# A hybrid recurrent layer on eight cores: a reordered lead, regrouped jobs and a fifth projection bank

### What is the reference?

```python
shift, scale, gate = jnp.split(jax.nn.silu(c) @ w_ada[l] + b_ada[l], 3, axis=-1)
shift_c, scale_c, gate_c = jnp.split(jax.nn.silu(c_ctx) @ w_ada[l] + b_ada[l], 3, axis=-1)
h = rmsnorm(x, norm_w[l]) * (1.0 + scale[:, None]) + shift[:, None]
hc = rmsnorm(xc, norm_w[l]) * (1.0 + scale_c) + shift_c
p = h @ w_in[l]
pc = hc @ (w_in[l, :, :HG_COLS] if last else w_in[l])
...
qc, vc, kcf, gcf, kcb, gcb = hgrn_prep(pc[..., :HG_COLS], lb_f, lb_b)
oc, s_f, s_b = bidir_scan(qc, kcf, kcb, vc, gcf, gcb, s0, s0)
q, v, kf, gf, kb, gb = hgrn_prep(p[..., :HG_COLS], lb_f, lb_b)
o, _, _ = bidir_scan(q, kf, kb, v, gf, gb, s_f, s_b)     # forward and backward, states from the context
y_hg = hgrn_out(o, p[..., 4 * HG_WIDTH:HG_COLS], hg_onorm_w[l], x.dtype)
y_cv = conv_branch(p[..., HG_COLS:], conv_w[l], grid=True)
y = jnp.concatenate([y_hg, y_cv], axis=-1) @ w_out[l]
x = x + gate[:, None] * y
...
return rmsnorm(x, final_norm_w)
```

### What was edited?

The queue of SP in the lead loads an adaLN piece, then a token tile, then a piece, and so on; two small constants and the gate's bias go later. The second block is squared ahead of the first evictions, and scaled before job 0. The first sixteen jobs run blocks 0 and 1 with heads 0 to 3, and then with heads 4 to 7. The preparation of the later blocks has a new order and new job numbers, with squares four jobs ahead of the transposes instead of three. The second gate weight (`wzb`) lies half in `W` and half in `hTp[0]`. In the main stage the ring of projection banks has five members.

```diff
-        preps = [("pre", 3), ("pre", 2), ("own", 3), ("pre", 1), ("own", 2), ("pre", 0), ("own", 1), ("ctx", 0), ("own", 0)]
+        wzb_sb = [W[:, 6 * D:8 * D].bitcast(BF16), hTp[0][:].rearrange("p j t -> p (j t)")]
+        preps = [("pre", 3), ("pre", 2), ("own", 3), ("own", 2), ("pre", 1), ("own", 1), ("pre", 0), ("ctx", 0), ("own", 0)]
...
-                  6: [0, 1, 2, 3], 7: [4, 5], 8: [6, 7, 0, 1]}
+                  6: [0, 1, 2, 3], 7: [4, 5], 8: [6, 7, 8, 9]}
...
-        xT_at = {p: 2 + 4 * (p - 1) if p < 8 else 28 for p in range(1, NPREP)}
-        for p in range(1, NPREP):
-            sq_at[p] = [xT_at[p] - 3 + i // 2 for i in range(prep_tiles[p])]
-        sq_at[7] = [xT_at[7] - 3] * 2
-        sq_at[8] = [25, 25, 27, 27]
+        xT_at = {1: 0, 2: 5, 3: 9, 4: 13, 5: 16, 6: 20, 7: 23, 8: 25}
+        xT_per = {1: 2, 2: 2, 3: 2, 4: 3, 5: 2, 6: 3, 7: 4, 8: 2}
+        sq_at = {p: [xT_at[p] - 4 + i // 2 for i in range(prep_tiles[p])] for p in range(2, NPREP)}
...
-        jobs = [(h, 0, hTp[k % 2], 512, k, True) for k in range(NBP) for h in range(NH)]
+        jobs = [(4 * g + h, 0, hTp[k % 2], 512, k, True) for g in range(2) for k in range(2) for h in range(4)]
+        jobs += [(h, 0, hTp[k % 2], 512, k, True) for k in range(2, NBP) for h in range(NH)]
...
             load_ss(2)
+            load_ss(3)
             load_xt(0)
-            load_ss(3)
+            load_ss(4)
+            load_xt(1)
+            load_ss(5)
             e.dma_start(out=lbl[:].rearrange("p a b c -> p (a b c)"), in_=lbl_d[:, :]).then_inc(S["d_lbl"], 16)
-            e.dma_start(out=onw[:], in_=onw_d[:, :]).then_inc(S["d_misc"], 16)
-            e.dma_start(out=convw[:].rearrange("p a b -> p (a b)"), in_=convw_d[:, :]).then_inc(S["d_misc"], 16)
...
-            load_xt(1)
             load_xt(2)
+            load_ss(6)
             load_xt(3)
-            for c in range(4, KD):
-                load_ss(c)
-            e.dma_start(out=gate_bc[:], in_=badag_d[:, :]).then_inc(S["d_gb"], 16)
-            for xi in range(4, NT):
-                load_xt(xi)
+            load_ss(7)
+            for p in range(1, NPREP):
+                if p == 3:
+                    e.dma_start(out=onw[:], in_=onw_d[:, :]).then_inc(S["d_misc2"], 16)
+                    e.dma_start(out=convw[:].rearrange("p a b -> p (a b)"), in_=convw_d[:, :]).then_inc(S["d_misc2"], 16)
+                    e.wait_ge(S["p_z"], 3)
+                for i in range(prep_tiles[p]):
+                    load_xt(tile0[p] + i)
...
             rstds(0)
+            for i in range(4):
+                squares(1, i)
+            rstds(1)
             e.wait_ge(S["v_mod"], 2)
...
-            for i in range(2):
-                squares(1, i)
...
-            e.wait_ge(S["p_ada"], KD - 4)
+            e.wait_ge(S["p_ada"], KD - 3)
             load_pa(0)
             scale(0)
+            e.wait_ge(S["p_ada"], KD - 1)
+            load_pa(1)
+            scale(1)
             e.wait_ge(S["p_ada"], KD)
-            load_pa(1)
             load_pa(2)
...
-                if n == xT_at[PREP_W] + 5:
+                if n == 24:
                     e.wait_ge(S["p_xT"], KD * (PREP_W + 1))
-                    e.dma_start(out=W[:, 4 * D:8 * D].bitcast(BF16), in_=wzb_d[:, :], max_dma_last_dim=4096).then_inc(S["d_zb"], 16)
+                    e.wait_ge(S["p_z"], n)
+                    e.wait_ge(S["p_v"], n)
+                    for g in range(2):
+                        e.dma_start(out=wzb_sb[g], in_=wzb_d[:, 4 * D * g:4 * D * (g + 1)], max_dma_last_dim=4096).then_inc(S[f"d_zb{g}"], 16)
...
-        PRJ = pb[0:4]
-        KT = pb[4][:, :].bitcast(BF16)
+        PRJ = pb[0:5]
...
             r = ring_at[(kind, i)]
-            if r >= 4:
-                was, idx = ring[r - 4]
+            if r == 4:
+                e.wait_ge(S["v_S"], 1)
+            if r >= 5:
+                was, idx = ring[r - 5]
                 e.wait_ge(S[freed_by[was]], idx + 1)
-            return PRJ[r % 4]
+            return PRJ[r % 5]
...
             def outer_G(n, t):
                 e.wait_ge(S["d_ktG"], 16 * (t + 1))
+                e.wait_ge(S["a_v"], unit_of(t) + 1)
...
         def stageC_sp(e):
             after_stageP(e)
+            e.dma_start(out=gate_bc[:], in_=badag_d[:, :]).then_inc(S["d_gb"], 16)
```

More of the change, by code:

```diff
@@ L56, in build @@
     with ExitStack() as es:
-        names = """d_lbl d_misc d_fw d_c d_ss0 d_ss1 d_ss2 d_ss3 d_ga d_gb d_ktF d_ktG d_x0 d_x1 d_x2 d_x3 d_x4 d_x5 d_x6 d_x7 d_x8 d_x9 d_x10 d_x11 d_sa0 d_sa1 d_sa2 d_sa3
-            d_pa0 d_pa1 d_pa2 d_pa3 d_pa4 d_pa5 d_pa6 d_pa7 d_zb
+        names = """d_lbl d_misc d_misc2 d_fw d_c d_ss0 d_ss1 d_ss2 d_ss3 d_ga d_gb d_ktF d_ktG d_x0 d_x1 d_x2 d_x3 d_x4 d_x5 d_x6 d_x7 d_x8 d_x9 d_x10 d_x11 d_sa0 d_sa1 d_sa2 d_sa3
+            d_pa0 d_pa1 d_pa2 d_pa3 d_pa4 d_pa5 d_pa6 d_pa7 d_zb0 d_zb1
             d_wh0 d_wh1 d_wc0 d_wc1 d_wo0 d_wo1 d_wo2 d_wo3 d_xr0 d_xr1 d_xr2 d_out0 d_out1 d_out2
@@ L106, in build @@
         vt = [W[:, 3332 + 256 * i:3588 + 256 * i].bitcast(BF16).rearrange("p (a b) -> p a b", b=128) for i in range(2)] + [vt2[:]]
-        wzb = W[:, 4 * D:8 * D].bitcast(BF16).rearrange("p (h j c) -> p h j c", h=NH, j=KD)
-        preps = [("pre", 3), ("pre", 2), ("own", 3), ("pre", 1), ("own", 2), ("pre", 0), ("own", 1), ("ctx", 0), ("own", 0)]
+        wzb_sb = [W[:, 6 * D:8 * D].bitcast(BF16), hTp[0][:].rearrange("p j t -> p (j t)")]
+        wzb = [w.rearrange("p (h j c) -> p h j c", h=4, j=KD) for w in wzb_sb]
+        preps = [("pre", 3), ("pre", 2), ("own", 3), ("own", 2), ("pre", 1), ("own", 1), ("pre", 0), ("ctx", 0), ("own", 0)]
         NPREP = len(preps)
@@ L124, in build @@
         last_at = [max([prep_of[y] for y in range(xi) if home[y] == home[xi]], default=-1) for xi in range(NT)]
-        xT_at = {p: 2 + 4 * (p - 1) if p < 8 else 28 for p in range(1, NPREP)}
-        sq_at = {}
-        for p in range(1, NPREP):
-            sq_at[p] = [xT_at[p] - 3 + i // 2 for i in range(prep_tiles[p])]
-        sq_at[7] = [xT_at[7] - 3] * 2
-        sq_at[8] = [25, 25, 27, 27]
+        xT_at = {1: 0, 2: 5, 3: 9, 4: 13, 5: 16, 6: 20, 7: 23, 8: 25}
+        xT_per = {1: 2, 2: 2, 3: 2, 4: 3, 5: 2, 6: 3, 7: 4, 8: 2}
+        sq_at = {p: [xT_at[p] - 4 + i // 2 for i in range(prep_tiles[p])] for p in range(2, NPREP)}
         rstd_at = {p: max(sq_at[p]) for p in sq_at}
@@ L141, in hT_dest @@
             return hTc[:, j, :] if kind == "ctx" else hTp[(NBP - 1 - b) % 2][:, j, :]
-        jobs = [(h, 0, hTp[k % 2], 512, k, True) for k in range(NBP) for h in range(NH)]
+        jobs = [(4 * g + h, 0, hTp[k % 2], 512, k, True) for g in range(2) for k in range(2) for h in range(4)]
+        jobs += [(h, 0, hTp[k % 2], 512, k, True) for k in range(2, NBP) for h in range(NH)]
+        job_of = {(h, k): n for n, (h, d, hT, N, k, own) in enumerate(jobs)}
         for h in range(NH):
@@ L158, in xT_groups @@
             for p in range(1, NPREP):
-                per = 4 if preps[p][0] == "ctx" else 2
-                out += [(p, j) for j in range(KD) if xT_at[p] + j // per == n]
+                out += [(p, j) for j in range(KD) if xT_at[p] + j // xT_per[p] == n]
             return out
@@ L296, in stageP_pe @@
                     e.wait_ge(S["v_ev"], 4 * NPREP)
-                    e.wait_ge(S["d_zb"], 16)
+                if d == 1 and h % 4 == 0:
+                    e.wait_ge(S[f"d_zb{h // 4}"], 16)
                 if n >= 2:
@@ L302, in stageP_pe @@
                         e.wait_ge(S["a_ev" if j % 2 == 0 else "v_ev"], j // 2 + 1)
-                    mm = e.matmul(pb[n % 2][:, 0:N], lhsT=wpa[:, h, 0, j, :] if d == 0 else wzb[:, h, j, :], rhs=hT[:, j, 0:N],
+                    mm = e.matmul(pb[n % 2][:, 0:N], lhsT=wpa[:, h, 0, j, :] if d == 0 else wzb[h // 4][:, h % 4, j, :], rhs=hT[:, j, 0:N],
                                   start=(j == 0), stop=(j == KD - 1))
@@ L380, in stageP_act @@
                         evict(p, j, pb[6])
-                for p in range(1, NPREP):
+                for p in range(2, NPREP):
                     for x in range(prep_tiles[p]):
@@ L414, in scan @@
                     if 0 < k:
-                        e.wait_ge(S["g_cy"], NH * (k - 1) + h + 1)
+                        e.wait_ge(S["g_cy"], job_of[(h, k - 1)] + 1)
                     e.tensor_tensor_scan(out=Ep[n % 2][:, 0:N][:, ::-1], data0=fp[n % 2][:, 514 - N:514][:, ::-1], data1=ones512[:, 0:N],
@@ L429, in stageP_dve @@
                 e.tensor_copy(out=mrow[:, g * 512:(g + 1) * 512], in_=pb[2 + g][0:2, :]).then_inc(S["v_row"], 1)
-            e.wait_ge(S["d_misc"], 64)
+            e.wait_ge(S["d_misc"], 32)
             e.wait_ge(S["p_mT"], 1)
@@ L601, in bank_of @@
         def bank_of(kind, i):
-            return PRJ[ring_at[(kind, i)] % 4]
+            return PRJ[ring_at[(kind, i)] % 5]
         def take_bank(e, kind, i):
             r = ring_at[(kind, i)]
-            if r >= 4:
-                was, idx = ring[r - 4]
```

(7 more changed lines are left out.)

### What does the profiler show before the change?

One profiled execution on the slowest core, in us unless ns is written; L12 is line 12 of the kernel. 1 busy time (PEld: TensorE's weight loads), 2 busy tenths in 40 slices (PEclk: granted clock), 3 DMA queues, 4 the chain that ended last, 5 costly groups with the idle time before them and its releaser, 6 DMA issues.

```text
span 1000.7 us, 22191 instructions; the slowest of 8 cores (995.4 to 1000.7 us)
## 1 busy us (share of the span) xinstructions
PE 932.1 (93%) x6880; PEld 541.1 (54%) x6880; DVE 671.6 (67%) x1188; ACT 555.9 (56%) x920; POOL 400.1 (40%) x549
## 2 busy tenths in 40 slices
PE   6779999979989999999999999999999999799996
PEld 1157777757745545555555555555555555344442
DVE  0046766656865668888888888888888888534533
ACT  1266766673455546666766666666666666312222
POOL 0223222320013236455464555546455464434342
PEclk9889999998999999999999999999999999899999
DMA  8997265390050015216025134043043035624442
GB/s 259 288 238 164 86 134 132 54 169 2 2 173 7 7 22 79 39 22 111 13 36 92 18 61 68 17 65 59 18 70 54 17 65 90 142 85 142 144 148 105
DMA packets 63122, 87.47 MB, mean 87 GB/s; under 512 B 37536, under 2 KB 37536, under 8 KB 62112
## 3 DMA queue, kind: packets, MB, share of 16 engines
q1 hardware_dynamic: 48208, 56.69, 19.6%
q0 software_dynamic: 14800, 29.36, 18.4%
HBM read 98.62 MB, written 8.39 MB: 107 GB/s over the span
## 4 chain that ended last, share of the span: by engine, by line
PE 84%; POOL 4%; ACT 3%; DMA 3%; issue 2%; DVE 2%; SPq 1%; ACTq 0%; DVEq 0%; POOLq 0%
PE pb L639 44%; PE pb L780 11%; PE pb L748 6%; PE pb L321 5%; PE pb L303 4%; PE pb L254 2%; POOL s_xt L479 2%; PE pb L264 2%; DMA s_W<-w_ss 2%; PE pb L668 1%; PE pb L632 1%; DMA s_wpa<-w_pa 1%; ACT s_junk L337 1%; PE pb L657 1%; POOL s_W L479 1%
## 5 line engine op out<-in xcount | busy, mean ns | idle before, releaser
L639 PE MATMUL pb<-s_hT_own,s_wc 128*128 128x512 bf16 x1024 | 238.8, 381 | 1.8 <-DVE s_gate_bc L988 1.8
L639 PE MATMUL pb<-s_hT_own,s_wh 128*128 128x512 bf16 x1024 | 235.8, 379 | 0.0
L639 PEld LDWEIGHTS pb<-s_hT_own,s_wc 128*128 128x128 bf16 x1024 | 98.0, 98 | 109.8 <-issue 6.4
L639 PEld LDWEIGHTS pb<-s_hT_own,s_wh 128*128 128x128 bf16 x1024 | 97.7, 98 | 106.7
L1183 POOL TENSOR_SCALAR s_acc<-s_u,s_convw 128x512 f32<-128x512 f32 x32 | 22.9, 716 | 183.3 <-PE pb L692 170.3
L780 PE MATMUL pb<-s_hT_own,s_ymixT 128*128 128x512 bf16 x384 | 89.5, 382 | 2.0 <-POOL s_ymixT L1140 0.9
L321 PE MATMUL pb<-s_wpa,s_hTp 128*128 128x128 bf16 x1024 | 69.6, 232 | 0.0
L303 PE MATMUL pb<-s_hTp,s_wpa 128*128 128x512 bf16 x256 | 62.3, 387 | 7.2 <-DMA s_wpa<-w_pa 7.1
L1115 POOL TENSOR_SCALAR s_SpF<-s_UF,s_rF 128x128 bf16<-128x128 f32 x120 | 44.7, 373 | 58.4 <-DVE s_UF L926 55.9
L321 PEld LDWEIGHTS pb<-s_wpa,s_hTp 128*128 128x128 bf16 x1024 | 67.1, 105 | 1.2 <-issue 0.6
L748 PEld LDWEIGHTS pb<-s_wh,s_hT_own 128*128 128x128 bf16 x1024 | 60.9, 99 | 11.4 <-issue 4.1
(11 more groups left out here) (159 smaller groups left out, 1871.3 us busy)
## 6 DMA issues: line engine op xcount, KB each, us to landing
s_wh<-w_hd POOLq DMA_DIRECT2D x8, 1280.0 KB, 12.2
s_wc<-w_cv POOLq DMA_DIRECT2D x8, 1024.0 KB, 10.2
s_W<-w_ss SPq DMA_DIRECT2D x7, 1024.0 KB, 16.6
s_xt<-x_pre SPq DMA_DIRECT2D x12, 512.0 KB, 17.3
s_xt<-x_own SPq DMA_DIRECT2D x12, 512.0 KB, 7.8
s_wc<-x_own SPq DMA_DIRECT2D x11, 512.0 KB, 3.7
out<-s_wc SPq DMA_DIRECT2D x11, 512.0 KB, 2.6
s_wpa<-w_pa POOLq DMA_DIRECT2D x8, 512.0 KB, 11.6
```

What stands on the lines that cost most here:

```text
L639: mm = e.matmul(bank[:, :], lhsT=w[:, j, :], rhs=hT_own[:, b, j, :], start=(j == 0), stop=(j == KD - 1))
```

### How fast was the old version?

| | us |
|---|---|
| median of 3 runs (1001.4 to 1142.38) | 1003.28 |
| profiled execution: its time / span of the slowest core | 1001.74 / 1000.7 |
| PE busy | 932.1 (93%) |
| DVE busy | 671.6 (67%) |
| ACT busy | 555.9 (56%) |
| POOL busy | 400.1 (40%) |
| 0 to 100 us, 40 slices of the page, PE tenths | 6 7 7 9 |

### What did the forecast say?

The prediction took TensorE to bound the kernel. Its terms, 4 (lead) + 3 (weight tiles) + 12 (scaled tokens and context) + 1 (clock) + 1 (fifth bank) = 21 us off 1003, gave 982 us, range 971 to 993.

### What happened to the run time?

Faster: a run takes 1.1% less time than it did.

The changed kernel takes 992.1 us (median; 991.27 to 993.13) against 1003.3 us before: ratio 0.9894, 95% interval 0.9873 to 0.9915. In some executions of a kernel the cores of a die show a lower granted clock and the time is longer, up to 1142.38 us before the change; the medians and ratios here leave these out. By the ratio the gain is 10.6 us, half of the 21 us that were forecast. The time lies at the upper end of the range that was stated, and within 2% of before, where a gain of more than 2% was thought the likelier outcome.

The account below looks back on a forecast made before the run.

Parts of the forecast that it names:

- 3 us for weight tiles: First eight jobs: four weight tiles needed instead of eight, shrinking a 7.1 us wait; 3 us kept.
- 12 us for scaled tokens and the context: Jobs: squaring a job earlier and other slots for the context's block shorten TensorE's waits; 12 us kept.
- 1 us for the clock: TensorE: fewer pauses should leave it less time at its lower clock; 1 us, as a guess.
- I keep 12 of these 20.5: Jobs: of waits of 12.7 and 4.6 us for scaled tokens and 3.2 us at the context, 12 us are won.
- The lead: 4 us forecast: adaLN product: 6 us from pieces queued between tokens, less what squaring the second block early takes back; 4 us kept.
- TensorE can work through a piece every 4.2 us as they land; I expect the last product at 42 us instead of 48: Lead: adaLN pieces queued between token tiles, same bytes, let the last product come earlier; a gain of 6 us.
- The part on ScalarE: Lead: squaring the second block before the first eviction waits for tiles landing after the last piece; gain 6 cut to 4.
- The main stage: 1 us forecast: Main stage: TensorE busy 98.17 of 100 us from 300 to 400 us, so the fifth projection bank wins 1 us.
- The rival that was named: Job 0: second block's tiles land late, eight early jobs shift about 10 us, time near 996 us; within 2% had 0.44.

### Why the prediction fell short

**What made the kernel faster.** The main cause is that PE in the state stage waits less for scaled tokens and for weights: the 32 jobs over tokens take 173.2 us instead of 188.0, mean of the cores, a gain of 14.8 us. On core 0 all its waits from 60 to 250 us fell from 28.2 to 18.0 us, and its granted clock from 60 to 245 us rose from 0.93 to 0.96. The waits for scaled tokens fell from 17.3 us to none. With the squares put back to three jobs ahead of the transposes, 10.8 us of them returned and the 32 jobs took 178.1 us; what removed the longest of the others, 5.7 us, was not tested. The waits for weight tiles fell from 7.1 to 1.9 us. With the first sixteen jobs put back to eight heads of one block in a row, 7.2 us of them stood there again and the time rose from 0.9894 to 0.9945 of before, 5 us.

**The step that failed most: the cost of the new places was put at nothing.** For the jobs the forecast had 3 us for weight tiles, 12 us for scaled tokens and the context, and 1 us for the clock. These 16 us are close to the 14.8 measured, but by luck: a larger gain and an unforeseen cost cancel. The step "I keep 12 of these 20.5" counted what the old waits would leave, and not what the new schedule adds. The change puts three groups of transposes into the jobs of two blocks, where two stood before, with two banks to hold them, so PE waits inside the job until ScalarE has emptied a bank: 7.4 us on core 0. The context had four groups a job before the change as well, with 3.2 us of such waits, which the forecast counted among those to win. They grew to 5.9 us, because ScalarE now squares the last block and loads two tables right in front of the context's eviction. Together these waits cost 13.3 us where 3.2 us stood, and job 16 to 24 became longer, 53.4 us instead of 49.5. With two groups a job for the later of the two blocks and for the context, and the squares that go with them moved too, the stretch takes 39.3 us and the kernel 977.0 us, 14 us less than the change as made. The 32 jobs then take 158.6 us, 29.4 less than before and nearly twice the gain that was forecast for them; some of it is the context's old packing, which the change itself had left as it was. The forecast didn't see that cost in the diff.

**The lead: 4 us forecast, none measured.** A second step failed, "TensorE can work through a piece every 4.2 us as they land; I expect the last product at 42 us instead of 48". The last product ended at 46.6 us before and at 48.6 us after, means of the cores, and at 46.5 to 47.8 us in five further runs that keep this lead and change something behind it. Both orders put the same eight pieces and four token tiles, 10 MB, into one queue up to the last piece, and the transfer engines are busy throughout from 6 to 42 us in both (core 0, before and then changed: from:to, us, busy of PE, PEld, DVE, ACT, POOL; clock, share of the transfer engines, GB/s):

```profile
6.00:42.00 36.00, 26.27 (x51) 4.30 (x50) 0.35 (x2) 6.39 (x12) 5.33 (x5) 0.91 1.00 303
6.00:42.00 36.00, 26.31 (x56) 4.65 (x56) 0.35 (x2) 6.37 (x12) 0.93 (x1) 1.00 1.00 313
```

The last piece was requested at 24.9 us before and 24.8 us after, once a buffer was free, and landed at 42.4 and 43.3 us, means of the cores (41.4 to 42.1 us in the five further runs). So the new order spreads the waits of PE over the pieces and leaves the landing of the last one where it was; PE waits 17.3 us for pieces instead of 14.7. No run puts the old order of the queue back by itself. Requesting the second block 7 us later moved the last product by no more than runs differ. The Trainium skill, in "DMA: Bandwidth & Descriptors", section "Queues, rings and completion order", says that each DMA engine takes a queue's descriptors in ring order, and the run agrees: what stands behind the piece in that queue did not hold it up. The part on ScalarE held: its squares of the second block wait for tiles that land after 45 us, and the first eviction came at 53.0 us instead of 50.4 (51.0 to 52.0 us in the five further runs).

**The main stage: 1 us forecast, 3.2 us lost.** The forecast read the fifth bank in the full stretch, from 300 to 400 us, and put the load of the gate's bias, which moved in front of the gate weights, at nothing. The first transposed key tile shares their queue. It landed 24.6 us into the main stage instead of 22.2, means of the cores, and PE waited 5.7 us for it on core 0, where no such wait stood before. With that load put back into the state stage, the tile landed at 22.2 us again, and the entry of the main stage, up to the end of its gate product, took 76.1 us instead of 79.3, as before the change. The fifth bank won nothing there: it cut a wait for a bank from 3.6 to 2.1 us, PE then reached the key tile earlier and waited, and its clock fell in that wait. With four banks the entry took 77.2 us.

**The sum.** In the profiled executions: lead 4 forecast and -1.6 measured (-0.3 to -0.6 in the five further runs), jobs 16 and 14.8, main stage 1 and -3.2 at the entry with 0.4 won after it: 21 against 10.4 us in the spans. The rival that was named, early jobs 10 us late because the second block's tiles land late, didn't occur: job 8 came 4.9 us earlier than before.

### What carries over to other kernels?

Before the work of a gap is packed into fewer gaps, count the buffers that it passes through: in this kernel a third group of transposes in a job that had two banks waited, within the job, for all that the emptying engine still had in front of it. In a queue that was full from 6 to 42 us another order of the same 10 MB didn't bring the last piece earlier; taking bytes out of such a queue is what is left to try, and no run here did. A load moved to "where nothing is critical" should be followed to the first short transfer on the same queue behind it.

### What did the runs show of the hardware?

The price of a short wait on PE was more than the wait. In the changed kernel, after PE had been idle for 3.77 us at 166 us, the next 32 matmuls of the values took 2.87 us, and after 4.32 us at 188 us they took 3.62 us, where they take 1.95 us otherwise; the granted clock from 155 to 200 us was 0.89, and it was 1.00 once the waits were gone. From 60 to 245 us on core 0 it was 0.93 before, 0.96 with the change and 1.00 with two groups of transposes a job. That is why 10 us of waits taken away made the kernel 14 us faster.

A short DMA transpose behind bulk loads of its queue landed when they were done. The first key tile landed 24.6 us into the main stage, 0.5 us after the last of the gate weights; with 0.5 MB less in front of it the weights ended at 21.7 us and the tile landed at 22.2. The median of these transposes from request to landing is 2.4 us.
